# A hybrid decoder layer on eight cores: the squares of q and k on ScalarE instead of VectorE

**Profile.** How to read it: one execution, slowest core, us unless ns; L and a number is a source line. 1 busy time by engine, 2 the same in 40 slices (tenths; PEclk the granted TensorE clock), 3 DMA queues, 4 the chain that set the end, 5 groups by cost and what they waited for, 6 DMA issues and landing times.

```text
span 940.3 us, 20509 instructions; the slowest of 8 cores (929.0 to 940.3 us)
## 1 busy us (share of the span) xinstructions
PE 847.9 (90%) x6864; PEld 537.7 (57%) x6864; DVE 554.1 (59%) x1030; ACT 472.6 (50%) x1116; POOL 204.9 (22%) x465
## 2 busy tenths in 40 slices
PE   0275989989998999999999999999999999999996
PEld 0232556565564556555466665766766766666763
DVE  1166899999999999878434353442535334353412
ACT  1466978977687878567432333323333332333311
POOL 6042353443333344224100010010100000010000
PEclk9887999999999999999999999999999999999998
DMA  8999967422025333309994021110212012021101
GB/s 168 163 204 178 167 116 123 91 47 43 6 36 124 46 47 46 46 7 153 169 184 85 12 90 25 62 40 13 91 23 91 12 34 79 12 90 23 46 1 45
DMA packets 57174, 71.50 MB, mean 76 GB/s; under 512 B 18800, under 2 KB 44528, under 8 KB 57072
## 3 DMA queue, kind: packets, MB, share of 16 engines
q0 software_dynamic: 32352, 38.82, 28.6%
q1 hardware_dynamic: 24720, 31.37, 11.6%
HBM read 96.93 MB, written 8.39 MB: 112 GB/s over the span
## 4 chain that ended last, share of the span: by engine, by line
PE 71%; DMA 8%; issue 7%; ACT 6%; DVE 6%; another core or an unknown queue 1%; POOL 1%; DVEq 0%; ACTq 0%; POOLq 0%; SPq 0%
PE pb L1091 24%; PE pb L1120 18%; PE pb L923 15%; PE pb L935 6%; DMA arena<-w_in 5%; DMA arena<-arena 2%; ACT arena L1148 2%; DVE arena L1417 2%; PE pb L1033 1%; DMA arena<-x 1%; ACT arena L1140 1%; PE pb L1023 1%; DVE arena L1502 1%; PE pb L1014 1%
## 5 line engine op out<-in xcount | busy, mean ns | idle before, releaser
L923 PE MATMUL pb<-arena 128*128 128x512 bf16 x896 | 223.8, 388 | 16.8 <-DMA arena<-w_in 10.8
L1091 PE MATMUL pb<-arena 128*128 128x256 bf16 x2048 | 230.3, 274 | 6.0 <-ACT arena L1148 3.9
L1120 PE MATMUL pb<-arena 128*128 128x512 bf16 x1008 | 222.6, 379 | 0.0
L1091 PEld LDWEIGHTS pb<-arena 128*128 128x128 bf16 x2048 | 200.3, 98 | 38.9 <-issue 9.7
L1547 DVE TENSOR_TENSOR arena<-arena 128x512 bf16<-128x512 f32 x128 | 87.5, 692 | 162.6 <-ACT arena L1299 162.6
L1120 PEld LDWEIGHTS pb<-arena 128*128 128x128 bf16 x1008 | 98.6, 98 | 112.3
L1299 ACT ACTIVATE arena<-pb 128x512 f32<-128x512 f32 x128 | 76.3, 596 | 158.9 <-PE pb L1091 141.7
L923 PEld LDWEIGHTS pb<-arena 128*128 128x128 bf16 x896 | 80.8, 99 | 96.2 <-issue 27.6
L1417 DVE SCALAR_TENSOR_TENSOR arena<-arena 128x512 f32<-128x512 f32 x144 | 106.3, 753 | 20.2 <-ACT arena L1191 16.8
L1597 POOL TENSOR_SCALAR arena<-arena 128x1 f32<-128x1 f32 x64 | 12.7, 199 | 475.4 <-DVE arena L1555 229.6
L1137 ACT ACTIVATE arena<-arena 128x1024 bf16<-128x1024 f32 x16 | 16.9, 1057 | 85.5 <-DVE arena L1377 85.5
(11 more groups left out here) (176 smaller groups left out, 1156.3 us busy)
## 6 DMA issues: line engine op xcount, KB each, us to landing
arena<-x SPq DMA_DIRECT2D x32, 512.0 KB, 5.4
arena<-w_ff POOLq DMA_DIRECT2D x16, 1024.0 KB, 22.6
arena<-w_ada POOLq DMA_DIRECT2D x12, 1024.0 KB, 15.8
out<-arena SPq DMA_DIRECT2D x15, 512.0 KB, 2.9
arena<-w_in POOLq DMA_DIRECT2D x7, 1024.0 KB, 80.5
arena<-w_out POOLq DMA_DIRECT2D x2, 1024.0 KB, 15.0
arena<-b_ada SPq DMA_DIRECT2D x4, 256.0 KB, 14.1
arena<-w_post SPq DMA_DIRECT2D x2, 256.0 KB, 22.7
```

Of the source, the lines that this page charges most:

```text
L923: i = pe.matmul(ps, lhsT=lhsT, rhs=rhs, start=(kc == 0), stop=(kc == 7))
L1091: i = pe.matmul(pbanks[n % 2][:, j * 256:(j + 1) * 256], lhsT=w[:, kc, c0:c0 + 128], rhs=yT[:, kc, g * 256:(g + 1) * 256], start=(kc == 0) ...
L1120: i = pe.matmul(pbanks[2 + 2 * t + nh], lhsT=hidT[b % 2][:, f, t * 128:(t + 1) * 128], rhs=ff2_s[:, fc, nh * 512:(nh + 1) * 512], start=(f ...
```

**Starting point.**

| | before |
|---|---|
| median of 3 runs | 940.7 us |
| profiled execution, its own time | 941.79 us |
| its span on the slowest core | 940.3 us |
| spans of the eight cores | 929.0 to 940.3 us |
| TensorE busy (matrix products) | 847.9 us, 90% |
| VectorE busy | 554.1 us, 59% |
| ScalarE busy | 472.6 us, 50% |
| GpSimd busy | 204.9 us, 22% |

**Computes.**

```python
def l2norm(t):
    return t * lax.rsqrt(jnp.sum(t * t, axis=-1, keepdims=True) + EPS)

def token_mixer(h, w_in, ...):
    proj = h @ w_in
    qkv, z, a, b, s_b, s_c, s_h = jnp.split(proj, SPLIT_OFFSETS, axis=-1)
    qkv = jax.nn.silu(causal_depthwise_conv(qkv, dn_conv_w)).astype(jnp.float32)
    q, k, v = [t.reshape(bsz, seq, N_DN_HEADS, DN_HEAD_DIM) for t in jnp.split(qkv, 3, axis=-1)]
    q, k = l2norm(q), l2norm(k)
    ...
    o = gated_delta_rule_chunked(q, k, v, g, beta)
    o_dn = (rmsnorm(o, dn_norm_w) * zg).astype(h.dtype).reshape(bsz, seq, D_DN)
    y_sc = s_b * causal_depthwise_conv(s_c * s_h, sc_conv_w)
    return jnp.concatenate([o_dn, y_sc], axis=-1) @ w_out

# in reference(): x is (8, 2048, 1024), 4 heads of 128, d_ff 4096
y = token_mixer(h, w_in[l], ...)
x = x + g_m * rmsnorm(y, post_mix_norm_w[l])
h = rmsnorm(x, pre_ffn_norm_w[l]) * (1.0 + sc_f) + sh_f
y = jnp.square(jax.nn.relu(h @ w_ff1[l])) @ w_ff2[l]
```

**Patch.** The square of a pair of blocks is computed by ScalarE's Square and no longer by VectorE's product of the buffer with itself. The plan's block moves to ScalarE with a duration of 0.95 us in place of 0.6 us, so the lists of all engines are drawn up anew. The semaphore changes its name and its sender.

```diff
@@ in plan() @@
-            P.add("dve", ("ssq", j, 0, 0), 0.6, u, behind=[("dve", "q", 12 * g + 2 * b + a, 0, 7) for a in range(2)] + ([("pe", "ssq", j - 1, 0, 1)] if j else []), listed=prior("dve", "ssq", j, 0, 0))
-            P.add("pe", ("ssq", j, 0, 1), 0.25, u - 900, behind=[("dve", "ssq", j, 0, 0)], listed=prior("pe", "ssq", j, 0, 1), takes=ring)
+            P.add("act", ("ssq", j, 0, 0), 0.95, u, behind=[("dve", "q", 12 * g + 2 * b + a, 0, 7) for a in range(2)] + ([("pe", "ssq", j - 1, 0, 1)] if j else []), listed=prior("act", "ssq", j, 0, 0))
+            P.add("pe", ("ssq", j, 0, 1), 0.25, u - 900, behind=[("act", "ssq", j, 0, 0)], listed=prior("pe", "ssq", j, 0, 1), takes=ring)
@@ numbering of ScalarE's small copies @@
-    if _kind in ("gates", "ssq") or (_kind == "gb" and _step == 3):
+    if _kind == "gates" or (_kind == "ssq" and _step == 1) or (_kind == "gb" and _step == 3):
@@ TensorE's program @@
-                    pe_at.wait_ge(sq_dve, idx + 1)
+                    pe_at.wait_ge(sq_act, idx + 1)
@@ ScalarE's program @@
+                elif kind == "ssq" and step == 0:
+                    g, b = idx // 4, idx % 4
+                    act_at.wait_ge(qk_dve, g * 12 + 2 * b + 2)
+                    if idx >= 1:
+                        act_at.wait_ge(ring_pe, ring_done("ssq", idx - 1, 0))
+                    act.activation(out=SQ, in_=qkvT[g % 2][:, 2 * b:2 * b + 2, :], func=AF.Square).then_inc(sq_act, 1)
@@ VectorE's program @@
-                elif kind == "ssq":
-                    g, b = idx // 4, idx % 4
-                    dve_at.wait_ge(qk_dve, g * 12 + 2 * b + 2)
-                    if idx >= 1:
-                        dve_at.wait_ge(ring_pe, ring_done("ssq", idx - 1, 0))
-                    qq = qkvT[g % 2][:, 2 * b:2 * b + 2, :]
-                    dve.tensor_tensor(out=SQ, in0=qq, in1=qq, op=ALU.mult).then_inc(sq_dve, 1)
```

More of the change, by code:

```diff
@@ L681, in build_program @@
         qk_dve = sem("qk_dve")
-        sq_dve = sem("sq_dve")
+        sq_act = sem("sq_act")
         zt_act = sem("zt_act")
```

**Effect.** Change in run time: +0.8%.

The changed kernel is slower: 949.88 us against 943.58 us (medians of 10 runs each), a ratio of 1.008 with a 95% interval of 1.0045 to 1.0114. Some executions of both kernels ran long with a lower granted clock on one die or both; the medians contain them, the ratio does not. In the profiled executions the mean span of the eight cores went from 935.3 to 943.9 us.

What follows compares the result with a forecast made beforehand. From 115 to 400 us no engine alone was the limit, with TensorE 93% and VectorE 94% busy. A third of VectorE's 8.2 us relief, 2.7 us, off 940.7 gave 938.0 us, with 929 to 947 holding it 8 times in 10.

Steps and rivals of the forecast that it cites:

- The amounts moved: From 115 to 400 us: 8.2 of VectorE's 11 us leave, 12.9 of ScalarE's added 17 us arrive, no more table switches.
- The 500 us behind 440 us should stay as they are: Behind 440 us, 485.7 us of it TensorE: no square of q or k, so no change expected.
- The gain of a third of VectorE's relief, 2.7 us: From 115 to 400 us: at most 8.2 us come back, a third of that counted as net gain.
- the delta rule's copies behind a Square: On ScalarE, in order: each Square can hold a 0.38 us copy up to 1.07 us, eating part of the gain.
- The redrawn lists pack TensorE's fillers worse: With Squares ahead of the chain's copies in most of 16 places, costs half of 12.9 us: 947 us.
- the sentence on the other side: Strongest case for slower: Squares ahead of copies plus worse-packed lists, 947 us; slower by over 0.5% had chance 0.24.

**Why the prediction was wrong.**

The prediction was 938.0 us, a gain of 2.7 us. The kernel became 0.8% slower. Its median of 949.88 us lies beyond the upper end of 947 us, and so does the ratio of 1.008 on the 940.7 us from which the prediction started, 948.2 us.

**The main cause.** The order of work on every engine is a list that the kernel's `plan()` draws up greedily from estimated durations. The change redraws the lists of all engines, and the new lists are worse. They leave 38 blocks of the output projection behind the end of the delta rule in place of 32, and the stretch from there to the MLP grew from 30.0 to 34.8 us, out of the 8.8 us by which the MLP starts later (means of eight cores, as are all times of landmarks and waits here). With the new lists and the squares put back on VectorE that stretch was again 34.8 us (and the kernel 957.13 us, ratio 1.017); with the old lists and the squares on ScalarE it was 29.6 us (944.48 us, ratio 1.004). The other 3.9 us are the later end of the delta rule. There the wait of TensorE's products that grew most is for a product of VectorE inside the delta rule, from 0.4 to 3.1 us, and it follows the lists: 5.3 us with the new lists and the squares on VectorE, 0.4 us with the old lists and the squares on ScalarE. That the lists matter without any change of engine was shown by altering one estimated duration from 0.6 to 0.65 us in the kernel before: ratio 1.0084. And altering one from 0.95 to 0.97 us in the changed kernel took its ratio from 1.008 to 1.0034 with every instruction on the same engine.

**ScalarE's load costs as well, where the lists are not drawn for it.** With the old lists kept, moving the squares delayed the MLP by 3.1 us, and TensorE waited 4.0 us for the squares in place of 0.9 us. In the changed kernel that wait was only 1.5 us, and in the changed kernel redrawn with 0.97 us the delta rule ended when it did before the change (446.6 against 446.3 us).

Step by step:

- **The amounts moved were right.** The prediction took 11 us off VectorE, put 17 us onto ScalarE (16 Squares of 1.07 us) and expected no more table loads; a Square took 1.058 us, and the table loads stayed at ten. From 115 to 400 us VectorE fell to 91% as forecast. ScalarE rose to 80%, where 81% was forecast: by 9.8 us in place of 12.9, as other work of its redrawn list lies outside that stretch now.
- **"The 500 us behind 440 us should stay as they are" was wrong in what it took for granted.** They hold no square of q or k, but their first 40 us hold the mixer's leftovers, the output projection. That is where such work, which can fill gaps of TensorE, lands when it finds no place earlier: 485.7 us of TensorE's work there became 491.5 us (slowest cores; 480.3 and 488.8 us as means of eight).
- **The gain of a third of VectorE's relief, 2.7 us, was the step that set the wrong sign.** It had no term for the lists, and its own term was not found either. With the squares all but left out and the lists unchanged, which took 7.7 us off VectorE, the kernel gained 0.07% (0.9993, interval 0.9976 to 1.0009). VectorE was 94% busy and yet, under these lists, did not bound the stretch: the landmark that it should have moved, the last transposition of the delta rule, moved by 0.9 us. In the changed kernel VectorE's gate products waited 15.9 us for ScalarE's Tanh in place of 7.5 us, and still 13.6 us with the new lists and the squares back on VectorE.
- **ScalarE's cost was looked for mainly in the wrong place.** The prediction spoke of the delta rule's copies behind a Square. With the old lists and the squares on ScalarE, the profile puts the largest new wait on TensorE's sum of the squares itself (4.0 us in place of 0.9): TensorE runs its list in order, and a Square of 1.06 us, put where a product of 0.68 us stood, ends later. The largest new wait for one of the copies was 1.0 us. That the copies cost more with more squares is likely, since each Square done twice delayed the MLP by 21.2 us and only 13.1 us of TensorE's waiting is for the squares, but no run separated it.
- **The lists were treated as a side risk.** "The redrawn lists pack TensorE's fillers worse" stood in the sentence on the other side, with 947 us together with ScalarE's cost. The first half of that is the mechanism that was seen; the sum of the forecast put it at nothing. The net gain of 2.7 us, 0.3%, should have been held against what a redraw alone does, which two runs show: 0.02 us more in one estimate took the changed kernel from a loss of 0.8% to one of 0.34%, and 0.05 us more in one took the kernel before to a loss of 0.84%.

One path through the runs (leave the squares out, then do them on ScalarE, both with the old lists, then take the new lists) gives the sum at the MLP's first product: -0.9 us for VectorE's relief, +4.1 us for ScalarE's Squares under the old lists, +5.6 us for the new lists, 8.8 us in all. Along the other path (the new lists first, with the squares on VectorE) it is +15.0 us for the new lists and -6.3 us for moving the squares. The lists cost in both; whether the engine costs or saves depends on the lists, and on where the moved squares were put in them, of which one way was measured. The split into single numbers is therefore one of this path and no property of the change.

The Trainium skill says in "Perfetto Trace Analysis", section "Optimizing Scalar/DVE Operations", that offloading to ScalarE may make sense where VectorE is saturated. Here VectorE was 94% busy over the stretch, and neither taking the work away (0.9993) nor moving it (1.004 under the same lists) made the kernel faster.

What stays open: why these lists are worse than those of before. The greedy choice gives no single reason, and the lists differ in 683 of TensorE's 794 places. Only 4.2 of the 8.8 us show as idle time of TensorE ahead of the MLP (78.1 us before, 82.3 us after); the rest is longer busy time of the same products, and no run shows what lengthens it. With only two draws of lists measured for ScalarE and two for VectorE, it is not settled either whether ScalarE's lists are worse on average or only in this draw.

**What to carry to other kernels.**

Where the order of the work is drawn up by a greedy plan, a change of one duration is a change of everything. Compare a change also with the old lists kept and the block alone moved, and redraw the unchanged kernel and the changed one once or twice with slightly other estimates, before a difference under 1% is put down to the instruction. Count what is left behind the end of the longest chain: here six more blocks that stood there cost 4.8 us. And a busy share of 94% does not make an engine the limit: take its work away in a trial run and see whether the landmark moves.

The plan's own end said the right sign here before any run (470.1 to 478.1 us, +8.0, against +8.8 measured), but not the right order of all: it had the redraw at 0.65 us 3.9 us under the changed kernel, which measured about as slow. It is a cheap warning, not a forecast.

**What the runs showed that was not expected.**

- A cost that is not linear: 16 Squares on ScalarE cost 0.4% and 32 cost 2.0%, with the lists the same.
- TensorE's busy time for the same 6864 products was 847.9 us before and 852.3 us after. The ends of these pipelined products are modelled, so a sum of busy time is no measure of their number. The counts in a window are closer to it, though two of the eight cores of each trace lack some 90 of the 6864.
